# Hybrid RG-LRU / spatial-gating layer: the second sample tile's early stage is issued among the first tile's down-projection

## The chip, the cores and the metric

One Trainium2 chip, all 8 cores, each with the same program on its own data: two prompt sequences of 256 tokens (one tile of 512 columns) and half of one latent sequence (1024 of 2048 tokens, two tiles of 512 columns). The metric is the time in microseconds (us) of the slowest core; lower is better.

## The reference, cut to what matters

```python
def mixer(h, h0_fwd, h0_bwd, p):
    z = h @ p["w_in"]
    xr, yr, u, v = jnp.split(z, [...], axis=-1)        # 512 columns each
    xc = dw_conv(xr, ...)
    hf = rglru_direction(xc, h0_fwd, ..., False)
    hb = rglru_direction(xc, h0_bwd, ..., True)
    o_lru = jax.nn.gelu(yr) * (hf + hb)
    u = jax.nn.gelu(u)
    vc = jax.nn.gelu(v).reshape(...)                   # chunks of 128 positions
    s = jnp.einsum("gpq,bnqgc->bnpgc", p["sgu_ws"], vc) + p["sgu_bs"].T[:, :, None]
    o_sgu = u * s.reshape(...)
    o = jnp.concatenate([rms_norm(o_lru, p["g_lru"]), rms_norm(o_sgu, p["g_sgu"])], axis=-1)
    return o @ p["w_out"], hf[:, -1], hb[:, 0]

def layer(x, mod, h0_fwd, h0_bwd, p, grid):
    sh1, sc1, g1, sh2, sc2, g2 = jnp.split(mod, N_MOD, axis=-1)   # mod = silu(c) @ w_ada + b_ada
    h = rms_norm(x, p["norm1"]) * (1 + sc1) + sh1
    o, hf, hb = mixer(h, h0_fwd, h0_bwd, p)
    x = x + g1 * o
    h = rms_norm(x, p["norm2"]) * (1 + sc2) + sh2
    x = x + g2 * conv_ffn(h, p, grid)                  # up, conv of width 3, silu(g) * val, down
    return x, hf, hb
```
The outputs are the final RMS norm of x for prompt and sample, and the prompt's final RG-LRU states.

## The kernel before, in words

Activations lie feature-major: 1024 features are 8 blocks of 128 partitions, a tile has 512 token columns. f32 tiles are slots of `S`, bf16 tiles slots of `H`, the recurrence's inputs and outputs are in `A`. The residual input x of a tile takes slots XT = 0 to 7 of `S`; there is one such place, so the three tiles of the program (prompt, sample tile 0, sample tile 1) use it one after the other. `load_x` (line 340) fills it with one DMA on SP's queue, and the tile's result leaves from it by one DMA (line 613).

Every engine runs its instructions in the order in which the Python code emits them; `Prog` derives the semaphore waits from the named slots. Weights come through a ring of `NSLOT` = 6 slots: `wload` takes the next unit and issues, on POOL's queue, all units up to four ahead, each of which waits until the products that used its slot are done. All matmuls are recorded on line 218, ScalarE (ACT) activations on 226, VectorE (DVE) scalar_tensor_tensor on 229 and tensor_tensor on 233.

A tile goes through these stages:
- `phase_b1` (489): y-projection, 4 output blocks of 8 products each; ACT gelu, DVE product with the recurrence's output, ACT square. `b1_finish` (506) norms the result: 4 products with ones, ACT Ln and Exp, 4 DVE operations.
- `phase_b2` (512): `load_x`; the u-projection (4 blocks of 8 products, ACT gelu); the v-projection (64 products of 256 columns, ACT gelu); `after_v`, which is `b1_finish` for the sample tiles; the spatial gating (SGU: 16 small products, 8 DVE operations, squares, norm, 4 DVE operations); the out-projection (8 blocks of 8 products, each followed by a DVE operation that adds x); the second norm; the FFN's up-projection (24 steps, tag "f"); its down-projection (8 blocks of 24 products, tag "d", each followed by a DVE operation into x); final norm and store.

The generators `yield` so that `interleave(main, side, rate)` can mix two of them: after every yield of `main` the side is advanced by `rate` steps. The prompt's `phase_b2` is mixed so with `sample_front`, which computes conv and recurrence of the sample tiles in 48 steps: a conv step is one ACT operation, 4 DVE operations and a DVE cast; a gate step is 4 products, 6 ACT operations and 2 DVE ones; a square-root step is 4 ACT operations; a scan step is 6 DVE operations (and two copies); the last two steps are 4 DVE additions each. They come in this order: conv of tile 3 (steps 1 to 4), then backward gates of tile 3 merged with the conv of tile 2 (5 gates, 6 conv, 7 gates, 8 conv, 9 square roots, 10 conv, 11 scan, 12 conv, 13 scan), and so on; 42 to 46 are the backward direction of tile 0 (gates, gates, square roots, scan, scan), 47 and 48 the additions. The rate is 3 per untagged yield, and `phase_b2` yields after each u block, each v block, the SGU and each out-projection block. Four hooks, two after u block 1 and two after u block 3, load the later modulation weights (`wada`, four units of the ring each) and multiply them; each ends with two small DVE additions into `modT`. Then the two sample tiles follow one after the other, each `phase_b1` and `phase_b2` to the end.

```python
    interleave(phase_b2(xp_d, 0, True, H2, 1, 256, yp_d, 0, mod_hooks), sample_front(), {None: 3.0, "f": 0.0, "d": 6.0})
    for t in range(2):
        drain(phase_b1(HK + 8 * t, ..., finish=False))
        drain(phase_b2(xs_d, t * T, True, HK + 8 * t, 0, 64, ys_d, t * T, after_v=b1_finish))
```

Of the kernel before, what the change touches and what calls it, by code (L numbers as in the profile page):

```python
# [131 lines left out]
def _build(wsched):  # L132
# [8 lines left out]
    xs_d = dram("xs", [D, 2048])  # L141
    xp_d = dram("xp", [D, 512])
# [10 lines left out]
    ys_d = dram("ys", [D, 1024], kind="ExternalOutput")  # L153
    yp_d = dram("yp", [D, 512], kind="ExternalOutput")
# [7 lines left out]
    pp = sb("pp", [128, NPP])  # L162
# [6 lines left out]
    wsT = sb("wsT", [128, 4, 128], BF16)  # L169
# [27 lines left out]
    H2 = 24  # L197
# [3 lines left out]
    def pcol(name, i=0):  # L201
        c = _off[name] + i
        return pp[:, c:c + 1]
# [13 lines left out]
    def mm(out, lhsT, rhs, start, stop, reads, writes):  # L217
        P.op("pe", lambda e: e.matmul(out, lhsT=lhsT, rhs=rhs, start=start, stop=stop), reads, writes)  # L218

    def act(out, in_, func, reads, writes, bias=None, scale=None):  # L220
        kw = {}
        if bias is not None:
            kw["bias"] = bias
        if scale is not None:
            kw["scale"] = scale
        P.op("act", lambda e: e.activation(out=out, in_=in_, func=func, **kw), reads, writes)  # L226

    def stt(out, in0, scalar, in1, op0, op1, reads, writes):
        P.op("dve", lambda e: e.scalar_tensor_tensor(out=out, in0=in0, scalar=scalar, in1=in1, op0=op0, op1=op1),  # L229
             reads, writes)  # L230
# [14 lines left out]
    def psq(out, in_, reads, writes):  # L245
        act(out, in_, AF.Square, reads, writes)
# [21 lines left out]
    def drain(g):  # L268
        for _ in g:
            pass  # L270

    def interleave(main, side, rate):
        acc = 0.0
        ds = False
        for tag in main:
            acc += rate.get(tag, rate[None])
            while acc >= 1.0 and not ds:
                acc -= 1.0
                try:
                    next(side)  # L280
                except StopIteration:
                    ds = True
        for _ in side:
            pass
# [44 lines left out]
    def mod2keys(v):  # L329
        return [("mod", v, 2 * u0) for (u0, u1) in MOD2]  # L330
# [7 lines left out]
    def load_x(src_d, col0, xb=None):  # L338
        xb = XT if xb is None else xb
        P.op("sp", lambda e: e.dma_start(out=S[:, xb:xb + 8, :],  # L340
                                         in_=src_d.rearrange("(k p) t -> p k t", p=128)[:, :, col0:col0 + T]),
             (), [("S", xb + k) for k in range(8)], dma=("xload", xb))

    def rstd_bank(sq0, nk, dim):
        b0 = sbank()
        for k in range(nk):
            mm(ps[:, b0, :], ones_bf[:], H[:, sq0 + k, :], k == 0, k == nk - 1, ["ones_bf", ("H", sq0 + k)], [("ps", b0)])
        act(ps[:, b0, :], ps[:, b0, :], AF.Ln, [("ps", b0), "pp"], [("ps", b0)], bias=pcol("eps"), scale=1.0 / dim)
        act(ps[:, b0, :], ps[:, b0, :], AF.Exp, [("ps", b0)], [("ps", b0)], scale=-0.5)
        return b0  # L350
# [135 lines left out]
                    post_fn(c, dst, okeys)  # L486
            yield

    def phase_b1(hslot, hs_fn, hs_keys_fn, finish=True):
        slots = [None, None]  # L490
        for m in range(4):
            if m % 2 == 0:
                slots[m // 2] = wload(win_d[2 + m // 2], 2048)

            def evac(b, m=m):
                gy = GY + (m % 2)
                act(S[:, gy, :], ps[:, b, :], AF.Gelu_apprx_tanh, [("ps", b)], [("S", gy)])
                tt(S[:, OL + m, :], S[:, gy, :], hs_fn(m), ALU.mult, [("S", gy)] + hs_keys_fn(m), [("S", OL + m)])
                psq(H[:, SQ + m, :], S[:, OL + m, :], [("S", OL + m)], [("H", SQ + m)])
            proj_in(slots, hslot, m, evac)  # L500
            yield
        if finish:
            b1_finish()
        yield

    def b1_finish():
        rb_l = rstd_bank(SQ, 4, 512.0)
        for m in range(4):
            stt(H[:, OO + m, :], S[:, OL + m, :], pcol("glru", m), ps[:, rb_l, :], ALU.mult, ALU.mult,
                [("S", OL + m), ("ps", rb_l), "pp"], [("H", OO + m)])  # L510

    def phase_b2(x_src, x_col0, reload_x, hslot, v, rowlen, y_d, y_col0, hooks=(), after_v=None):
        hooks = list(hooks)
        """everything after o_lru: SGU branch, out-proj, residual, FFN, final norm, store. generator."""
        g1 = modT[:, 16:24, :]
        sh2 = modT[:, 24:32, :]
        g2 = modT[:, 40:48, :]
        mk = mod2keys(v)
        if reload_x:
            load_x(x_src, x_col0)  # L520
        slots = [None, None]
        for m in range(4):
            if m % 2 == 0:
                slots[m // 2] = wload(win_d[4 + m // 2], 2048)

            def evac(b, m=m):
                act(S[:, GU + m, :], ps[:, b, :], AF.Gelu_apprx_tanh, [("ps", b)], [("S", GU + m)])
            proj_in(slots, hslot, m, evac)
            if m % 2 == 1:
                for _ in range(2):  # L530
                    if hooks:
                        hooks.pop(0)()
            yield
        slots = [wload(win_d[6], 2048), wload(win_d[7], 2048)]
        for n in range(4):
            b = bank()
            for hf_ in range(2):
                s = slots[hf_]
                for k in range(8):
                    mm(ps[:, b, hf_ * 256:hf_ * 256 + 256], H[:, hslot + k, n * 128:n * 128 + 128],  # L540
                       wring[:, s, k * 256:k * 256 + 256], k == 0, k == 7, [("w", s), ("H", hslot + k)], [("ps", b)])
            act(H[:, GV + n, :], ps[:, b, :], AF.Gelu_apprx_tanh, [("ps", b)], [("H", GV + n)])
            yield
        if after_v is not None:
            after_v()
        for g in range(4):
            b = bank()
            for n in range(4):
                mm(ps[:, b, n * 128:n * 128 + 128], H[:, GV + n, g * 128:g * 128 + 128], wsT[:, g, :], True, True,
                   [("H", GV + n), "wsT"], [("ps", b)])  # L550
            tt(S[:, OS + g, :].rearrange("p (n q) -> p n q", q=128), ps[:, b, :].rearrange("p (n q) -> p n q", q=128),
               bsbc[:, g, :].unsqueeze(1).to_broadcast([128, 4, 128]), ALU.add, [("ps", b), "bsbc"], [("S", OS + g)])
            tt(S[:, OS + g, :], S[:, OS + g, :], S[:, GU + g, :], ALU.mult, [("S", OS + g), ("S", GU + g)], [("S", OS + g)])
            psq(H[:, SQ + 4 + g, :], S[:, OS + g, :], [("S", OS + g)], [("H", SQ + 4 + g)])
        rb_s = rstd_bank(SQ + 4, 4, 512.0)
        for m in range(4):
            stt(H[:, OO + 4 + m, :], S[:, OS + m, :], pcol("gsgu", m), ps[:, rb_s, :], ALU.mult, ALU.mult,
                [("S", OS + m), ("ps", rb_s), "pp"], [("H", OO + 4 + m)])
        yield
        for m in range(8):  # L560
            if m % 2 == 0:
                s = wload(wout_d[m // 2], 2048)
            b = bank()
            for k in range(8):
                mm(ps[:, b, :], wring[:, s, k * 256 + (m % 2) * 128:k * 256 + (m % 2) * 128 + 128], H[:, OO + k, :],
                   k == 0, k == 7, [("w", s), ("H", OO + k)], [("ps", b)])
            stt(S[:, XT + m, :], ps[:, b, :], g1[:, m, v:v + 1], S[:, XT + m, :], ALU.mult, ALU.add,
                [("ps", b), ("S", XT + m)] + mk, [("S", XT + m)])
            yield
# [54 lines left out]
    def acols(t):  # L624
        return slice(2 + t * T, 2 + (t + 1) * T)
# [89 lines left out]
                _w2calc()  # L715
        return h
    mod_hooks = [_mk_hook(i) for i in range(4)]
    interleave(phase_b2(xp_d, 0, True, H2, 1, 256, yp_d, 0, mod_hooks), sample_front(), {None: 3.0, "f": 0.0, "d": 6.0})

    for t in range(2):  # L720
        drain(phase_b1(HK + 8 * t, lambda m, t=t: A[:, m, acols(t)], lambda m, t=t: [("A", m, t)], finish=False))
        drain(phase_b2(xs_d, t * T, True, HK + 8 * t, 0, 64, ys_d, t * T, after_v=b1_finish))

    if dry:
        es.close()
# [118 lines left out]
```

How the kernel before makes its waits and increments, by code:

```python
            def body(e, mine=mine, ename=ename):  # L102
                waited = {}
                for o in mine:
                    tg = {}
                    for d in o.waits:
                        k, v = target(d)
                        if v > tg.get(k, 0):
                            tg[k] = v
                    for k, v in tg.items():
                        if waited.get(k, 0) < v:
                            e.wait_ge(sems[k], v)
                            waited[k] = v
                    ins = o.emit(e)
                    if o.signal:
                        key = ("dma", o.dma) if o.dma is not None else ("eng", o.eng)
                        ins.then_inc(sems[key], 16 if o.dma is not None else 1)
                if ename == "sp":
                    for k in final_wait_keys:
                        kk = ("dma", k)
                        if kk in totals:
                            e.wait_ge(sems[kk], totals[kk])
```

## Time and profile before

| | us |
|---|---|
| median of the 2 runs shown | 993.16 (992.77 to 993.55) |
| the profiled execution's own time | 995.19 |
| its span on its slowest core (core 3; the cores lie between 985.5 and 993.6) | 993.6 |
| TensorE matmul (PE) busy | 667.0 (67%) |
| VectorE (DVE) busy | 581.9 (59%) |
| ScalarE (ACT) busy | 456.3 (46%) |

The span is measured from the first to the last instruction of the slowest core of one execution. Times in the rows are us from its start. A timeline row gives start, duration, engine, line, operation, out<-in, how many instructions it merges and, in brackets, how long the engine was idle before it and what ended that.

### The profile page before, as it was taken

How to read it: one execution, taken by the hardware profiler on the slowest of the kernel's cores; microseconds unless marked ns; L12 is line 12 of the kernel's file. 1: busy time of each engine (PE TensorE's matmuls, PEld its weight loads, DVE VectorE, ACT ScalarE, POOL GpSimd, SP SyncE). 2: the span in 40 equal slices, each digit the busy share in tenths (PEclk: the TensorE clock that was granted, in tenths of full speed). 3: DMA queues.
4: the chain of work that ended last, by engine and by line, in shares of the span. 5: the costliest groups of instructions: out<-in, count | busy, mean ns of one | idle time of the engine just before them, and what ended most of it. 6: DMA issues, size and time to landing. Idle time of an engine off the chain costs nothing.

```text
span 993.6 us, 10993 instructions; the slowest of 8 cores (985.5 to 993.6 us)
## 1 busy us (share of the span) xinstructions
PE 667.0 (67%) x3080; PEld 284.7 (29%) x3080; DVE 581.9 (59%) x868; ACT 456.3 (46%) x682; POOL 95.4 (10%) x184
## 2 busy tenths in 40 slices
PE   0252425666442133629997995799979957999893
PEld 0110101112222011204443443244434432444341
DVE  3037842223659879868997134489971344899712
ACT  1245644555647376845453044464530545555302
POOL 1100000001110000001111210011111100111110
PEclk9995755667657566759999997899999978899997
DMA  8690243224993011107985999479868995789672
GB/s 158 122 162 15 43 115 123 101 81 71 163 175 63 0 21 22 32 11 123 152 142 94 136 168 237 94 126 151 129 105 142 172 223 99 122 141 150 100 126 85
DMA packets 37852, 111.65 MB, mean 112 GB/s; under 512 B 3361, under 2 KB 3617, under 8 KB 37794
## 3 DMA queue, kind: packets, MB, share of 16 engines
q0 software_dynamic: 25920, 87.70, 54.8%
q1 hardware_dynamic: 11874, 23.26, 7.2%
q8 instruction: 27, 0.44, 0.2%
q14 instruction: 31, 0.25, 0.1%
HBM read 192.33 MB, written 6.30 MB: 200 GB/s over the span
## 4 chain that ended last, share of the span: by engine, by line
PE 47%; DVE 23%; DMA 12%; issue 8%; ACT 8%; DVEq 1%; ACTq 0%; SPq 0%; POOL 0%; POOLq 0%
PE psum_all L218 47%; DVE sb_S L229 15%; DMA sb_wring<-wada 5%; DMA sb_S<-xp 3%; ACT sb_H L226 3%; DMA sb_S<-xs 3%; DVE sb_S L233 2%; ACT psum_all L226 2%; DVE sb_A L481 1%; ACT sb_S L226 1%; ACT L226 1%; DVE sb_S L481 1%; DVE sb_H L229 1%; DVE sb_A L477 1%; DVEq L112 1%
## 5 line engine op out<-in xcount | busy, mean ns | idle before, releaser
L218 PE MATMUL psum_all<-sb_H,sb_wring 128*128 128x512 bf16 x2272 | 558.4, 404 | 65.4 <-ACT sb_H L226 36.2
L218 PEld LDWEIGHTS psum_all<-sb_H,sb_wring 128*128 128x128 bf16 x2272 | 229.6, 102 | 391.8 <-issue 166.5
L229 DVE SCALAR_TENSOR_TENSOR sb_S<-psum_all,sb_pp,sb_S 128x504 f32<-128x504 f32 (+1 forms) x288 | 207.6, 741 | 26.6 <-ACT sb_S L226 10.9
L226 ACT ACTIVATE sb_H<-sb_S 128x512 bf16<-128x512 f32 x112 | 64.1, 621 | 261.4 <-PE psum_all L218 109.5
L218 PE MATMUL psum_all<-sb_H,sb_ones_bf 128*128 128x512 bf16 x112 | 44.6, 465 | 121.5 <-ACT sb_H L226 119.4
L226 ACT ACTIVATE sb_S<-psum_all,sb_pp 128x512 f32<-128x512 f32 x144 | 105.1, 766 | 14.7 <-PE psum_all L218 14.3
L229 DVE SCALAR_TENSOR_TENSOR sb_S<-psum_all,sb_modT,sb_S 128x512 f32<-128x512 f32 x48 | 35.9, 749 | 118.6 <-PE psum_all L218 116.4
L226 ACT ACTIVATE sb_S<-sb_S 128x512 f32<-128x512 f32 x72 | 45.4, 630 | 116.9 <-DVE sb_S L229 116.8
L229 DVE SCALAR_TENSOR_TENSOR sb_S<-sb_S,sb_w,psum_all 128x512 f32<-128x512 f32 x64 | 45.0, 744 | 76.5 <-ACT sb_H L226 63.2
L229 DVE SCALAR_TENSOR_TENSOR sb_S<-sb_A,sb_pp,sb_S 128x512 f32<-128x512 f32 (+1 forms) x96 | 63.5, 661 | 33.8 <-ACT sb_S L226 25.5
L253 POOL DMA_DIRECT2D sb_wring<-wup x72 | 38.0, 528 | 410.3 <-PE psum_all L218 409.9
L218 PE MATMUL psum_all<-sb_H,sb_gw 128*128 128x512 bf16 x64 | 27.7, 548 | 71.4 <-DVE sb_H L427 37.5
L226 ACT ACT_TABLE_LOAD x40 | 51.3, 1283 | 21.6 <-PE psum_all L218 8.4
L218 PEld LDWEIGHTS psum_all<-sb_H,sb_ones_bf 128*128 128x128 bf16 x112 | 11.2, 100 | 153.5 <-issue 148.9
L226 ACT ACTIVATE sb_H<-sb_S,sb_modT 128x512 bf16<-128x512 f32 x64 | 44.0, 723 | 23.8 <-DVE sb_S L229 23.8
L233 DVE TENSOR_TENSOR sb_H<-sb_S 128x512 bf16<-128x512 f32 x72 | 49.9, 692 | 8.4 <-ACT sb_S L226 1.3
L229 DVE SCALAR_TENSOR_TENSOR sb_S<-sb_S 128x512 f32<-128x512 f32 x64 | 43.8, 684 | 6.4 <-DVE sb_S L229 2.8
L253 POOL DMA_DIRECT2D sb_wring<-wdn x48 | 25.3, 528 | 138.2 <-PE psum_all L218 138.2
L229 DVE SCALAR_TENSOR_TENSOR sb_H<-sb_S,sb_pp,psum_all 128x512 bf16<-128x512 f32 x24 | 16.3, 742 | 34.0 <-ACT psum_all L226 34.0
L218 PE MATMUL psum_all<-sb_csil,sb_wring 128*128 128x2 bf16 x384 | 12.3, 165 | 34.5 <-DMA sb_wring<-wada 34.5
L253 POOL DMA_DIRECT2D sb_wring<-wada x24 | 12.8, 543 | 229.5 <-PE psum_all L218 229.2
L233 DVE TENSOR_TENSOR sb_S<-sb_S 128x512 f32<-128x512 f32 x44 | 29.0, 687 | 8.0 <-ACT sb_S L226 6.8
(57 smaller groups left out, 359.0 us busy)
## 6 DMA issues: line engine op xcount, KB each, us to landing
sb_wring<-wup POOLq DMA_DIRECT2D x72, 512.0 KB, 6.4
sb_wring<-wdn POOLq DMA_DIRECT2D x48, 384.0 KB, 5.9
sb_wring<-wada POOLq DMA_DIRECT2D x24, 512.0 KB, 13.7
sb_S<-xs SPq DMA_DIRECT2D x6, 2048.0 KB, 9.8
sb_wring<-win POOLq DMA_DIRECT2D x22, 512.0 KB, 9.6
sb_wring<-wout POOLq DMA_DIRECT2D x12, 512.0 KB, 10.3
sb_S<-xp SPq DMA_DIRECT2D x2, 2048.0 KB, 21.9
ys<-sb_S SPq DMA_DIRECT2D x2, 2048.0 KB, 16.2
```

Of the source, the lines that this page charges most:

```text
L112: e.wait_ge(sems[k], v)
L218: P.op("pe", lambda e: e.matmul(out, lhsT=lhsT, rhs=rhs, start=start, stop=stop), reads, writes)
L226: P.op("act", lambda e: e.activation(out=out, in_=in_, func=func, **kw), reads, writes)
L229: P.op("dve", lambda e: e.scalar_tensor_tensor(out=out, in0=in0, scalar=scalar, in1=in1, op0=op0, op1=op1), reads, writes)
L233: P.op("dve", lambda e: e.tensor_tensor(out=out, in0=in0, in1=in1, op=op), reads, writes)
L253: P.op("pool", lambda e: e.dma_start(out=wring[:, s, 0:nel], in_=src_ap), (), [("w", s)], dma=("w", s))
L477: P.op("dve", lambda e, dst=dst, a_=AS_ + i, b_=TI_ + i, tc=tc, ln=ln, ini=ini: e.tensor_tensor_scan(out=dst[:, tc:tc + ln], data0=S[:, a_ ...
L481: P.op("dve", lambda e, dst=dst, a_=AS_ + i, b_=TI_ + i, tc=tc, ln=ln, ini=ini: e.tensor_tensor_scan(out=dst[:, tc:tc + ln][:, ::-1], data ...
```

## The change

Three things are changed.

1. `phase_b2` is split in two. `_b2_early` holds the u- and v-projections and the SGU; `_b2_late` the out-projection and all that follows. `load_x` stands between them. A dictionary `L` names the slots for squares, v and the normed outputs, so that tile 1 can use others (`L1`) than tile 0's FFN does.
2. The early stages yield less often: `phase_b1` and the u-projection after every second block, the v-projection once after its four blocks. The prompt's mixing rate goes from 3 to 4 per untagged yield.
3. Tile 0 is run up to its first down-projection block. The seven remaining blocks are then mixed, one step after each, with tile 1's `phase_b1` and `_b2_early`; then come tile 0's final norm and store, then tile 1's `load_x` and `_b2_late`.

The diff, cut to its core (the rest renames slots to `L[...]`):

```diff
-    def phase_b1(hslot, hs_fn, hs_keys_fn, finish=True):
+    LDEF = {"SQ": SQ, "GV": GV, "OO": OO}
+
+    def phase_b1(hslot, hs_fn, hs_keys_fn, finish=True, L=None):
+        L = LDEF if L is None else L
...
-                psq(H[:, SQ + m, :], S[:, OL + m, :], [("S", OL + m)], [("H", SQ + m)])
+                psq(H[:, L["SQ"] + m, :], S[:, OL + m, :], [("S", OL + m)], [("H", L["SQ"] + m)])
             proj_in(slots, hslot, m, evac)
-            yield
+            if m % 2 == 1:
+                yield
         if finish:
-            b1_finish()
+            b1_finish(L)
         yield
...
-    def phase_b2(x_src, x_col0, reload_x, hslot, v, rowlen, y_d, y_col0, hooks=(), after_v=None):
+    def phase_b2(x_src, x_col0, reload_x, hslot, v, rowlen, y_d, y_col0, hooks=(), after_v=None, part="all", L=None):
         hooks = list(hooks)
-        """everything after o_lru: SGU branch, out-proj, residual, FFN, final norm, store. generator."""
+        L = LDEF if L is None else L
...
+        if part != "late":
+            yield from _b2_early(hslot, hooks, after_v, L)
+        if part == "early":
+            return
         if reload_x:
             load_x(x_src, x_col0)
+        yield from _b2_late(v, rowlen, y_d, y_col0, g1, sh2, g2, mk, L)
+
+    def _b2_early(hslot, hooks, after_v, L):
         slots = [None, None]
         for m in range(4):
...
             if m % 2 == 1:
                 for _ in range(2):
                     if hooks:
                         hooks.pop(0)()
-            yield
+                yield
         slots = [wload(win_d[6], 2048), wload(win_d[7], 2048)]
         for n in range(4):
...
-            act(H[:, GV + n, :], ps[:, b, :], AF.Gelu_apprx_tanh, [("ps", b)], [("H", GV + n)])
-            yield
+            act(H[:, L["GV"] + n, :], ps[:, b, :], AF.Gelu_apprx_tanh, [("ps", b)], [("H", L["GV"] + n)])
+        yield
         if after_v is not None:
             after_v()
...
         yield
+
+    def _b2_late(v, rowlen, y_d, y_col0, g1, sh2, g2, mk, L):
         for m in range(8):
...
-    interleave(phase_b2(xp_d, 0, True, H2, 1, 256, yp_d, 0, mod_hooks), sample_front(), {None: 3.0, "f": 0.0, "d": 6.0})
-
-    for t in range(2):
-        drain(phase_b1(HK + 8 * t, lambda m, t=t: A[:, m, acols(t)], lambda m, t=t: [("A", m, t)], finish=False))
-        drain(phase_b2(xs_d, t * T, True, HK + 8 * t, 0, 64, ys_d, t * T, after_v=b1_finish))
+    interleave(phase_b2(xp_d, 0, True, H2, 1, 256, yp_d, 0, mod_hooks), sample_front(), {None: 4.0, "f": 0.0, "d": 6.0})
+
+    def hsf(t):
+        return (lambda m: A[:, m, acols(t)]), (lambda m: [("A", m, t)])
+
+    L1 = {"SQ": XCB, "GV": HK, "OO": H2}
+    f0, k0 = hsf(0)
+    f1, k1 = hsf(1)
+    drain(phase_b1(HK, f0, k0, finish=False))
+    g0 = phase_b2(xs_d, 0, True, HK, 0, 64, ys_d, 0, after_v=b1_finish)
+    for tag in g0:
+        if tag == "d":
+            break
+
+    def s1_early():
+        yield from phase_b1(HK + 8, f1, k1, finish=False, L=L1)
+        yield from phase_b2(xs_d, T, False, HK + 8, 0, 64, ys_d, T, after_v=lambda: b1_finish(L1), part="early", L=L1)
+
+    interleave(g0, s1_early(), {None: 1.0})
+    drain(phase_b2(xs_d, T, True, HK + 8, 0, 64, ys_d, T, part="late", L=L1))
```

## Rows read from the trace of the kernel before

**Rows 1.** The page's groups of instructions: the loads of ACT's function tables.
```profile
L226 ACT ACT_TABLE_LOAD x40 | 51.3, 1283 | 21.6 <-PE psum_all L218 8.4
```

**Rows 2.** Windows: stretch, length, busy us (instructions) by engine, PE clock, DMA share, GB/s.
```profile
238.40:286.10 47.70, 19.63 (x294) 11.81 (x292) 24.05 (x44) 26.35 (x35) 9.93 (x19) 0.63 1.03 165
...
286.10:346.40 60.30, 17.54 (x95) 10.46 (x95) 54.24 (x81) 29.84 (x40) 1.24 (x3) 0.61 0.35 62
...
350.70:433.70 83.00, 34.02 (x92) 10.85 (x91) 72.74 (x97) 54.35 (x76) 2.11 (x4) 0.64 0.15 26
...
752.00:765.00 13.00, 13.00 (x62) 5.84 (x60) 1.94 (x3) 0.00 (x0) 2.65 (x5) 1.00 0.93 150
...
777.40:801.40 24.00, 23.73 (x145) 13.75 (x144) 8.79 (x13) 13.13 (x21) 3.54 (x7) 1.00 1.04 189
...
801.40:816.40 15.00, 4.93 (x25) 1.71 (x21) 8.84 (x14) 6.29 (x9) 0.16 (x1) 0.70 0.82 184
```

**Rows 3.** Timeline, 238 to 300 us: prompt's u and v stages with the hooks.
```profile
242.43 3.32 DVE L229 SCALAR_TENSOR_TENSOR sb_S<-sb_A,sb_pp,sb_S 128x512 f32<-128x512 f32 x4 [12.55 <-ACT sb_S L226]
...
257.30 0.24 DVE L233 TENSOR_TENSOR sb_modT<-psum_all,sb_pp 128x8 f32<-128x8 f32 x2 [3.16 <-PE psum_all L218]
...
257.63 0.69 ACT L226 ACTIVATE sb_S<-psum_all,sb_hba 128x512 f32<-128x512 f32 x1 [12.71 <-PE psum_all L218]
...
263.94 3.32 DVE L229 SCALAR_TENSOR_TENSOR sb_S<-sb_A,sb_pp,sb_S 128x512 f32<-128x512 f32 x4 [0.58 <-ACT sb_S L226]
...
267.30 1.14 POOL L253 DMA_DIRECT2D sb_wring<-wada  x2 [9.03 <-PE psum_all L218]
...
273.16 2.56 ACT L226 ACTIVATE sb_S<-sb_S,sb_pp 128x512 f32<-128x512 f32 x4
...
285.32 0.24 DVE L233 TENSOR_TENSOR sb_modT<-psum_all,sb_pp 128x8 f32<-128x8 f32 x2 [9.37 <-PE psum_all L218]
...
286.18 3.33 DVE L229 SCALAR_TENSOR_TENSOR sb_S<-sb_A,sb_pp,sb_S 128x512 f32<-128x512 f32 x4 [0.29 <-issue]
...
293.36 0.60 ACT L226 ACTIVATE sb_H<-psum_all 128x512 bf16<-128x512 f32 x1 [14.33 <-PE psum_all L218]
```

**Rows 4.** Timeline, 405 to 450 us: end of the mixed stretch, second norm, FFN.
```profile
409.24 3.57 PE L218 MATMUL psum_all<-sb_H,sb_wring 128*128 128x512 bf16 x8 [1.16 <-ACT sb_S L226]
...
418.44 3.21 ACT L226 ACTIVATE sb_H<-sb_S 128x512 bf16<-128x512 f32 x6
...
428.16 4.88 DVE L233 TENSOR_TENSOR sb_A<-sb_A 128x512 f32<-128x512 f32 x8
...
437.98 1.41 DVE L229 SCALAR_TENSOR_TENSOR sb_S<-sb_S,sb_w,psum_all 128x512 f32<-128x512 f32 x2 [4.28 <-ACT psum_all L226]
...
444.69 5.64 PE L218 MATMUL psum_all<-sb_H,sb_wring 128*128 128x512 bf16 x15 [0.42 <-ACT sb_H L226]
```

**Rows 5.** Timeline, 777 to 833 us: from sample tile 0 to tile 1.
```profile
779.53 13.97 PE L218 MATMUL psum_all<-sb_H,sb_wring 128*128 128x512 bf16 x64
...
782.45 5.35 DVE L229 SCALAR_TENSOR_TENSOR sb_S<-sb_S,sb_pp,psum_all 128x512 f32<-128x512 f32 x8 [4.11 <-ACT psum_all L226]
...
800.32 1.03 PE L218 MATMUL psum_all<-sb_H,sb_ones_bf 128*128 128x512 bf16 x4
...
813.42 0.37 SPq L340 DMA_DIRECT2D sb_S<-xs  x1
...
814.78 0.58 ACT L226 ACTIVATE psum_all<-psum_all 128x512 f32<-128x512 f32 x1
...
821.40 1.41 DVE L229 SCALAR_TENSOR_TENSOR sb_S<-psum_all,sb_modT,sb_S 128x512 f32<-128x512 f32 x2 [3.22 <-PE psum_all L218]
...
832.24 0.75 DVE L229 SCALAR_TENSOR_TENSOR sb_S<-psum_all,sb_modT,sb_S 128x512 f32<-128x512 f32 x1 [0.98 <-PE psum_all L218]
```

**Rows 6.** DMA: the POOL queue, 787.8 to 813.5 us (packets, MB, share); both `ys` stores.
```profile
q0 software_dynamic: 825, 2.99, 72.5%
...
DMA to landing us min/median/max: 6.9/16.2/25.5
```

More of the change, by code:

```diff
@@ L498, in evac, with b1_finish @@
                 tt(S[:, OL + m, :], S[:, gy, :], hs_fn(m), ALU.mult, [("S", gy)] + hs_keys_fn(m), [("S", OL + m)])
-                psq(H[:, SQ + m, :], S[:, OL + m, :], [("S", OL + m)], [("H", SQ + m)])
+                psq(H[:, L["SQ"] + m, :], S[:, OL + m, :], [("S", OL + m)], [("H", L["SQ"] + m)])
             proj_in(slots, hslot, m, evac)
-            yield
+            if m % 2 == 1:
+                yield
         if finish:
-            b1_finish()
+            b1_finish(L)
         yield
-    def b1_finish():
-        rb_l = rstd_bank(SQ, 4, 512.0)
+    def b1_finish(L=None):
+        L = LDEF if L is None else L
+        rb_l = rstd_bank(L["SQ"], 4, 512.0)
         for m in range(4):
-            stt(H[:, OO + m, :], S[:, OL + m, :], pcol("glru", m), ps[:, rb_l, :], ALU.mult, ALU.mult,
-                [("S", OL + m), ("ps", rb_l), "pp"], [("H", OO + m)])
-    def phase_b2(x_src, x_col0, reload_x, hslot, v, rowlen, y_d, y_col0, hooks=(), after_v=None):
+            stt(H[:, L["OO"] + m, :], S[:, OL + m, :], pcol("glru", m), ps[:, rb_l, :], ALU.mult, ALU.mult,
+                [("S", OL + m), ("ps", rb_l), "pp"], [("H", L["OO"] + m)])
+    def phase_b2(x_src, x_col0, reload_x, hslot, v, rowlen, y_d, y_col0, hooks=(), after_v=None, part="all", L=None):
         hooks = list(hooks)
+        L = LDEF if L is None else L
         g1 = modT[:, 16:24, :]
@@ L548, in phase_b2 @@
             for n in range(4):
-                mm(ps[:, b, n * 128:n * 128 + 128], H[:, GV + n, g * 128:g * 128 + 128], wsT[:, g, :], True, True,
-                   [("H", GV + n), "wsT"], [("ps", b)])
+                mm(ps[:, b, n * 128:n * 128 + 128], H[:, L["GV"] + n, g * 128:g * 128 + 128], wsT[:, g, :], True, True,
+                   [("H", L["GV"] + n), "wsT"], [("ps", b)])
             tt(S[:, OS + g, :].rearrange("p (n q) -> p n q", q=128), ps[:, b, :].rearrange("p (n q) -> p n q", q=128),
@@ L553, in phase_b2 @@
             tt(S[:, OS + g, :], S[:, OS + g, :], S[:, GU + g, :], ALU.mult, [("S", OS + g), ("S", GU + g)], [("S", OS + g)])
-            psq(H[:, SQ + 4 + g, :], S[:, OS + g, :], [("S", OS + g)], [("H", SQ + 4 + g)])
-        rb_s = rstd_bank(SQ + 4, 4, 512.0)
+            psq(H[:, L["SQ"] + 4 + g, :], S[:, OS + g, :], [("S", OS + g)], [("H", L["SQ"] + 4 + g)])
+        rb_s = rstd_bank(L["SQ"] + 4, 4, 512.0)
         for m in range(4):
-            stt(H[:, OO + 4 + m, :], S[:, OS + m, :], pcol("gsgu", m), ps[:, rb_s, :], ALU.mult, ALU.mult,
-                [("S", OS + m), ("ps", rb_s), "pp"], [("H", OO + 4 + m)])
+            stt(H[:, L["OO"] + 4 + m, :], S[:, OS + m, :], pcol("gsgu", m), ps[:, rb_s, :], ALU.mult, ALU.mult,
+                [("S", OS + m), ("ps", rb_s), "pp"], [("H", L["OO"] + 4 + m)])
         yield
+    def _b2_late(v, rowlen, y_d, y_col0, g1, sh2, g2, mk, L):
         for m in range(8):
@@ L564, in phase_b2 @@
             for k in range(8):
-                mm(ps[:, b, :], wring[:, s, k * 256 + (m % 2) * 128:k * 256 + (m % 2) * 128 + 128], H[:, OO + k, :],
-                   k == 0, k == 7, [("w", s), ("H", OO + k)], [("ps", b)])
+                mm(ps[:, b, :], wring[:, s, k * 256 + (m % 2) * 128:k * 256 + (m % 2) * 128 + 128], H[:, L["OO"] + k, :],
+                   k == 0, k == 7, [("w", s), ("H", L["OO"] + k)], [("ps", b)])
             stt(S[:, XT + m, :], ps[:, b, :], g1[:, m, v:v + 1], S[:, XT + m, :], ALU.mult, ALU.add,
```

## The prediction

> **What bounds the kernel now.** I read the spans of the cores first (within 1% of each other, so one core speaks for all), then the page's table of slices, then windows by stage, then the timeline at the two places that the change reorders.
>
> The windows [rows 2] show three regimes. From 238 to 286 us the DMA engines are full (share 1.03) with the modulation weights, and DVE is busy for 24.05 of 47.70 us. From 286 to 434 us DVE is the bound: 54.24 of 60.30 and 72.74 of 83.00 us busy, and most of the rest is the gap of about 0.08 us between its instructions. In a down-projection (752 to 765 us) PE is busy all the time, and so it is in the y-, u- and v-projections behind it (777.4 to 801.4: 23.73 of 24.00 us). Between 801.4 and 816.4 PE is busy for only 4.93 of 15.00 us: norm, SGU and norm follow each other over ACT, DVE and PE.
>
> **Part 1: rate 4 and fewer yields in the prompt's mixed stretch.** Count steps. Before, nine yields at rate 3 stand ahead of the out-projection (27 steps), of which 3 steps are emitted ahead of hook 1's additions and 9 ahead of hook 3's. After, there are four yields (16 steps): none ahead of hook 1, 4 ahead of hook 3. DVE takes its work in order, so what is emitted behind a hook's additions can't start before that hook's weights have landed.
>
> Hook 1's additions come at 257.30 and hook 3's at 285.32, after a wait of 9.37 us [rows 3]. The DMA engines are full until then, so I take both times as they are. Before, conv steps run from 242.43 on, and at 286.18 DVE starts step 10. After, conv steps 1 to 4 run from about 257.5, at 3.32 us and a cast of 0.43, 3.75 each: 15.0 us, done by 272.5. Then DVE waits for hook 3, and steps 5 to 9 are all still to do. Their DVE work is two conv steps (7.5 us) and four products of 0.61 us (2.4 us; eight DVE operations of that kind take 4.88 in [rows 4]): 9.9 us that lay under the DMA before and now stands behind it.
>
> There is more, since their ACT work is behind hook 3 too: the gates' products stand behind the hook's on PE. Before, ACT's first gate operation (257.63) was 6.3 us ahead of the conv that follows (263.94) [rows 3]. After, the first gate operation comes at about 285.8, so step 6 starts at 292.1 and ends at 295.9. Then come two products, 1.2 us (step 7), and step 8, which ends at 301. In the meantime ACT has finished the gates and step 8's first operation at 297. Then it has the four gelus of v (0.60 each, or 2.1 us in a row), the four square roots (2.56 [rows 3]), a table load ahead of each kind (1.28 [rows 1]) and step 10's first operation (0.8): 8.0 us. So step 10 starts at 305.0 in place of 286.18: **18.8 us late**. From there on DVE has the same work as before.
>
> At the end something is won. Before, the last out-projection block's DVE operation stands behind the additions of steps 47 and 48 (428.16 and 4.88 us), and then DVE waits 4.28 us for the norm's chain [rows 4]. After, rate 4 puts that operation ahead of steps 45 to 48 (two scan steps and eight additions, about 16 us of DVE), which hide the chain. I take 4.3 us off: **+14.5 us** for this part. Bounds: 9.9 - 4.3 = +5.6 if ACT's delay is filled with other work; 18.8 + 4.3 = +23 if the chain isn't hidden and one more wait of that size appears. I take 14.5 since each link has its own row.
>
> **Part 2: tile 1's early stage in tile 0's down-projection.** The seven side steps are y blocks 0 and 1, y 2 and 3, an empty one, u 0 and 1, u 2 and 3, v, and norm with SGU. They follow down blocks 1 to 7, so the SGU stands behind the *last* block. What moves into the mix is PE work, 20.8 us (779.53 to 800.32 [rows 5]), into a stretch in which PE has no time free: 62 products in 13.0 us are 210 ns each, 512 columns at one a cycle of the 2.4 GHz level. So PE needs the sum either way. The only gain is the small wait between the stages: before, the last down product ends at about 777.4, where the window of [rows 2] begins; after, at about 798.3, and the norm's products start there and not at 800.32: -2.0 us. ACT's and DVE's work of the early stage (13.13 and 8.79 us in 24 [rows 2]) was hidden under PE and still is. The SGU chain isn't overlapped by anything new.
>
> The Trainium skill, page Perfetto Trace Analysis, section Identifying the Most-Contended Engine, says that matmul busy time misjudges the headroom of TensorE and names the busy share of weight loads as one better measure. That share is 5.84 of 13.00 us [rows 2], which would speak for room in the down-projection. The same page's section Optimization Strategy says that interleaving regimes with different bounds may help; by these two the stage would hide, and that is the third rival below. The 210 ns per product say the opposite: both regimes are bound by PE.
>
> What is lost is the cover of the store and the reload. XT is one place: tile 1's x can't be loaded before tile 0's result has left. Before, final norm and store run under the early stage: final-norm operations from 782.45 to 787.8, store, load issued at 813.42, first out-projection result added at 821.40 [rows 5]. After, all of this stands behind the SGU in every queue:
> - The SGU norm's last ACT operation, 814.78 + 0.58 before, comes 2.0 us earlier: 813.4. Then 8 squares of 0.535 [rows 4] to 817.7, the sum, Ln and Exp (2.1 us) to 819.8, 8 DVE operations (5.35) to 825.2, and the store is issued.
> - The store: 6.9 us alone, 25.5 beside weights [rows 6]. In the latter stretch the POOL queue moved 2.99 MB, 5.7 units of 0.524 MB, in 72.5% of 25.7 us: 3.27 us of all engines per unit. After, the out-projection starts at 818.3 and frees a slot every second block; PSUM has six banks for it, so it gets six blocks done before it must wait for x, and three units are issued beside the store. 6.9 - 1.0 + 3 x 3.27 = 15.7 us: it lands at 840.9. Ends: 6.9 and 25.5.
> - The load: 813.42 to 821.40, 8.0 us: 848.9.
> - Blocks 0 to 5 are added from 848.9 on. Block 6 needs the first bank, 849.7. PE has idled for 18 us and runs at half clock: 8 products take 3.4 us (3.57 in [rows 4]). Two blocks: 856.5, the last addition at 856.8, against 832.24 [rows 5].
>
> From there (second norm, FFN, final norm, store) all is as before: **+24.6 us**. Bounds by the store: +15.8 and +34.4.
>
> SP's queue holds nothing else that is late: the store waits for the final norm, the load behind it for the store. POOL's queue keeps its order of units within the mix; down and early stage use a unit per byte at one pace (384 KB in 12 products of 512 columns, 512 KB in 16), so the ring doesn't run short.
>
> **Part 3: the split and the slots** move no work for the prompt and tile 0: 0 us. The prompt's and tile 0's reload depend only on earlier users of XT, which `_b2_early` doesn't touch, so they are issued when they were.
>
> **Sum.** 14.5 + 24.6 = 39.1 us on the profiled execution: 993.6 + 39.1 = 1032.7 of span, and its own time 995.19 becomes 1034.3. That execution is 2.0 us above the median of the runs shown, which gives 1032.3. I predict **1033 us**.
>
> **Rivals.**
> 1. *The modulation weights land sooner.* POOL idles 9.03 us until 267.30 because PE was held up [rows 3]; after, no gate products stand between the hooks. If hook 3 ended those 9.0 us earlier, part 1 would be +5.5 and the time 1024. For it: that wait. Against it: a DMA share of 1.03 around it, so units were queued all along.
> 2. *The store meets more weights than three units* and takes 25.5 us as before: part 2 is +34.4, the time 1042. For it: the same transfer did so before. Against it: PE stops asking for weights when its banks are full.
> 3. *The down-projection has room, and the early stage hides in it* (not slower by what can be measured). Its price is up to -20.8 us in place of nothing, so 39.1 - 20.8 = +18.3: 1011. It decides from the point where a product in the mix takes less than 210 ns of PE. Only with part 1 at its lower bound would it come near the old time (1002). For it: the weight-load share; against it: the rate of a column a cycle.
> 4. *The overlap is not where its name says*: if the SGU step fell ahead of the last block, its 15 us would hide under 5.2 us of products, and the sum be about 5 less, 1028. My count of yields speaks against it. It lies within the forecast's range.
>
> **How the numbers follow.** Forecast (with rival 4) 0.62, rival 1 0.15, rival 2 0.10, rival 3 0.08, anything else 0.05. The likeliest one's own range is 1018 to 1046; with the lower bounds of both parts (5.6 + 15.8 = 21.4, so 1015), rival 3, and the store's upper end with part 1 a little over its value, 1012 to 1048. Within 2%, about what a measurement of this kernel can tell from no change, is up to 1013: from the forecast 0.02, from rival 1 0.03, from rival 3 0.05: 0.10. Faster by more: 0.02 of rival 3 and 0.01 of the rest, 0.03. Slower: 0.87.
>
> **What would show it.** Right: in the profile after, DVE busy for less than 20 us (now 24.05) between 238 and 286 us; the prompt's FFN starting near 459 us (before 444.7 [rows 4]); products at about 213 ns through the mix; the `ys` store issued some 27 us behind the last down product; the load behind it; PE idle for about 18 us in the out-projection, ended by the DMA of x. Wrong: an out-projection that isn't stopped by x, or fewer us from the first down product to the SGU than the sum of both stages.

## The result and the profile after

The changed kernel takes 1035.88 us in the median (11 runs), the one before 993.98 us beside it (10 runs): a ratio of 1.0406, with an interval from 1.0385 to 1.0427. That is 40.4 us more on 993.98; forecast were 39.1 us more and 1033 us. Some executions, of either kernel, run some per cent longer with the cores of one die at a lower granted clock (0.74 for 0.82 in one of them), and each ratio in this text leaves them out, so it can differ a little from the quotient of the medians.

The page of the changed kernel, its span and first part (share of the span, instructions):

```profile
span 1033.0 us, 10950 instructions; the slowest of 8 cores (1020.9 to 1033.0 us)
...
PE 671.5 (65%) x3080; PEld 284.8 (28%) x3080; DVE 581.0 (56%) x868; ACT 447.7 (43%) x675; POOL 95.3 (9%) x184
```

PE and DVE are busy as long as before within 5 us, as the table ahead of the prediction gives it. ACT is busy for 8.6 us less: its function tables are loaded 33 times in place of 40, at 1.28 us each. So nearly all of the loss is idle time, and it has to be found by stages. Windows of the changed kernel (columns as in [rows 2]):

```profile
238.30:282.80 44.50, 14.19 (x274) 9.76 (x273) 14.08 (x26) 4.90 (x8) 8.97 (x17) 0.57 0.99 160
...
760.00:798.00 38.00, 38.00 (x178) 17.22 (x177) 5.94 (x9) 8.36 (x13) 7.23 (x14) 1.00 0.93 146
...
811.00:826.00 15.00, 4.28 (x25) 1.69 (x23) 8.64 (x13) 6.24 (x10) 0.53 (x1) 0.73 0.58 105
...
831.00:841.60 10.60, 10.60 (x48) 4.56 (x46) 5.36 (x8) 1.25 (x2) 1.06 (x2) 0.98 0.49 69
...
841.70:863.00 21.30, 0.00 (x1) 0.04 (x2) 0.90 (x2) 0.06 (x1) 0.53 (x1) 0.58 0.82 236
```

The first row answers to the first of [rows 2]: while the modulation weights come in, DVE is busy for 14.08 us. Before, cut at the same two events (hook 0's first product and hook 3's additions, 241.22 to 285.30), it was 23.53 us. The second lies in the mix of down-projection and early stage: 178 products in 38.00 us are 213 ns each, PE is busy throughout at full clock. The third is the SGU's chain, 4.28 of 15.00 us of PE, as 4.93 before. The fourth holds the first six blocks of the out-projection. The fifth has no match before: 21.3 us in which PE does nothing.

**The prompt's stretch.** Timeline of the changed kernel (its profiled core reaches the hooks 2.9 us earlier than the one of before, by hook 0's first product, 238.30 in place of 241.22):

```profile
253.97 0.24 DVE L233 TENSOR_TENSOR sb_modT<-psum_all,sb_pp 128x8 f32<-128x8 f32 x2 [12.97 <-PE psum_all L218]
...
254.12 3.31 DVE L229 SCALAR_TENSOR_TENSOR sb_S<-sb_A,sb_pp,sb_S 128x512 f32<-128x512 f32 x4
...
282.83 0.24 DVE L233 TENSOR_TENSOR sb_modT<-psum_all,sb_pp 128x8 f32<-128x8 f32 x2 [12.57 <-PE psum_all L218]
...
283.16 0.69 ACT L226 ACTIVATE sb_S<-psum_all,sb_hba 128x512 f32<-128x512 f32 x1 [19.75 <-PE psum_all L218]
...
289.48 3.33 DVE L229 SCALAR_TENSOR_TENSOR sb_S<-sb_A,sb_pp,sb_S 128x512 f32<-128x512 f32 x4 [0.59 <-ACT sb_S L226]
...
302.24 0.75 DVE L229 SCALAR_TENSOR_TENSOR sb_S<-sb_A,sb_pp,sb_S 128x512 f32<-128x512 f32 x1 [3.94 <-ACT sb_S L226]
...
442.37 4.88 DVE L233 TENSOR_TENSOR sb_A<-sb_A 128x512 f32<-128x512 f32 x8
...
447.16 1.40 DVE L229 SCALAR_TENSOR_TENSOR sb_S<-sb_S,sb_w,psum_all 128x512 f32<-128x512 f32 x2
...
453.88 21.32 PE L218 MATMUL psum_all<-sb_H,sb_wring 128*128 128x512 bf16 x85 [0.43 <-ACT sb_H L226]
```

Hook 1's additions (253.97) are directly ahead of the first conv step (254.12), which started at 242.43 before [rows 3]. Hook 3's come at 282.83, DVE having waited 12.57 us; the first gate operation of ACT follows at 283.16, the conv of step 6 at 289.48, and step 10 at 302.24, after another wait of 3.94 us for ACT. Before, step 10 was there at 286.18, 283.3 in this core's time, so it is now 19.0 us late. The additions of steps 47 and 48 (442.37) are now directly followed by the second norm (447.16), which in [rows 4] stood 9.82 us behind their start. From hook 3 to the FFN's unbroken products (453.88) it is 171.1 us, against 159.4 before (285.32 to 444.69): **+11.7 us**.

**From tile 0 to tile 1.** Timeline of the changed kernel:

```profile
811.01 1.03 PE L218 MATMUL psum_all<-sb_H,sb_ones_bf 128*128 128x512 bf16 x4
...
825.97 4.26 ACT L226 ACTIVATE sb_H<-sb_S 128x512 bf16<-128x512 f32 x8
...
832.50 5.36 DVE L229 SCALAR_TENSOR_TENSOR sb_S<-sb_S,sb_pp,psum_all 128x512 f32<-128x512 f32 x8 [3.61 <-ACT psum_all L226]
...
837.93 0.38 SPq L627 DMA_DIRECT2D ys<-sb_S  x1
...
854.22 0.37 SPq L340 DMA_DIRECT2D sb_S<-xs  x1
...
862.10 4.04 DVE L229 SCALAR_TENSOR_TENSOR sb_S<-psum_all,sb_modT,sb_S 128x512 f32<-128x512 f32 x6 [24.24 <-DMA sb_S<-xs]
...
863.00 6.55 PE L218 MATMUL psum_all<-sb_H,sb_wring 128*128 128x512 bf16 x16 [21.39 <-DVE sb_S L229]
...
869.65 0.75 DVE L229 SCALAR_TENSOR_TENSOR sb_S<-psum_all,sb_modT,sb_S 128x512 f32<-128x512 f32 x1 [2.23 <-PE psum_all L218]
```

The chain can be read from top to bottom: last down product and first norm product at 811.01; the final norm's squares only behind the SGU (825.97); its DVE operations (832.50); the store (837.93); the load of x, 16.3 us later (854.22); the first additions at 862.10, DVE having waited 24.24 us for that DMA; PE at 863.00, having waited 21.39 us for DVE to free a bank; the last addition at 869.65. From 811.01 it is 58.6 us, against 31.9 before (800.32 to 832.24 [rows 5]): **+26.7 us**.

Here are the DMA queues between store and load (POOL's weights, then SP's store; columns as in [rows 6]):

```profile
q0 software_dynamic: 393, 1.41, 53.7%
...
q1 hardware_dynamic: 1040, 2.10, 39.2%
```

Weights of 1.41 MB, 2.7 units of 0.524 MB, took 53.7% of the 16.3 us, which is 8.8 us or 3.25 us per unit; [rows 6] gave 3.27.

The remaining pieces are small. They begin or end with PE's unbroken run at tile 0's first down blocks, before and after (timelines of PE):

```profile
739.19 38.28 PE L218 MATMUL psum_all<-sb_H,sb_wring 128*128 128x512 bf16 x169 [3.42 <-DVE sb_H L233]
...
751.25 47.76 PE L218 MATMUL psum_all<-sb_H,sb_wring 128*128 128x512 bf16 x209 [3.41 <-DVE sb_H L233]
```

The stretch between the two places, from the prompt's FFN to this run, is 2.9 us longer (444.69 to 739.19 before, 453.88 to 751.25 after), the mix 1.4 us shorter (739.19 to 800.32, 751.25 to 811.01), the last stage 1.9 us longer, the start 2.9 us earlier. With 11.7 + 0.4 us for the prompt (0.4 lies ahead of hook 3) and 26.7 that makes 39.3 us, the whole of what the two spans differ by.

### The profile page after: what moved, and what is told of

It reads as the page before. It is cut to its first block, busy times and chain, and to the rows that moved or that the text cites. A ratio compares the mean times of both kernels' runs of the same rounds, so it can differ in the third digit from the quotient of the medians.

```text
span 1033.0 us, 10950 instructions; the slowest of 8 cores (1020.9 to 1033.0 us)
## 1 busy us (share of the span) xinstructions
PE 671.5 (65%) x3080; PEld 284.8 (28%) x3080; DVE 581.0 (56%) x868; ACT 447.7 (43%) x675; POOL 95.3 (9%) x184
## 4 chain that ended last, share of the span: by engine, by line
PE 46%; DVE 23%; DMA 13%; ACT 9%; issue 8%; DVEq 1%; ACTq 0%; SPq 0%; POOL 0%; POOLq 0%
PE psum_all L218 46%; DVE sb_S L229 15%; ACT sb_H L226 3%; DMA sb_S<-xs 3%; DMA sb_S<-xp 3%; DMA sb_wring<-wada 3%; ACT sb_S L226 2%; DVE sb_S L233 2%; DMA ys<-sb_S 2%; ACT psum_all L226 2%; DMA sb_wring<-win 2%; ACT L226 1%; DVE sb_S L481 1%; DVE sb_A L481 1%; DVE sb_H L229 1%
## 5 line engine op out<-in xcount | busy, mean ns | idle before, releaser
L218 PE MATMUL psum_all<-sb_H,sb_ones_bf 128*128 128x512 bf16 x112 | 47.7, 493 | 120.4 <-ACT sb_H L226 119.3
L226 ACT ACTIVATE sb_S<-psum_all,sb_pp 128x512 f32<-128x512 f32 x144 | 104.8, 767 | 17.5 <-PE psum_all L218 17.1
L226 ACT ACTIVATE sb_H<-sb_S,sb_modT 128x512 bf16<-128x512 f32 x64 | 44.1, 724 | 31.2 <-DVE sb_S L229 31.0
L226 ACT ACT_TABLE_LOAD x33 | 42.3, 1283 | 32.2 <-PE psum_all L218 24.5
L226 ACT ACTIVATE sb_S<-sb_S,sb_lamh 128x512 f32<-128x512 f32 x32 | 26.1, 814 | 32.7 <-DVE sb_A L477 14.6
L253 POOL DMA_DIRECT2D sb_wring<-wdn x48 | 25.3, 528 | 138.1 <-PE psum_all L218 138.1
L218 PEld LDWEIGHTS psum_all<-sb_H,sb_gw 128*128 128x128 bf16 x64 | 7.3, 117 | 109.4 <-issue 108.2
```

Source lines behind the costliest of these rows:

```text
L253: P.op("pool", lambda e: e.dma_start(out=wring[:, s, 0:nel], in_=src_ap), (), [("w", s)], dma=("w", s))
```

## The experiments

The theory was that the two losses are independent: steps emitted behind the hooks, and a store and reload that lost their cover. The main rivals were that the mix itself costs, that rate 4 and coarse yields cost by themselves, and that only one of the two places matters. Each run is compared with the kernel before in the same group of runs. "Part 1" and "part 2" are those of the prediction.

**One part at a time.** First the kernel before with the yields and the rate alone:

```diff
             if m % 2 == 1:
...
-            yield
+                yield
...
-            yield
+        yield
         if after_v is not None:
...
-    interleave(..., sample_front(), {None: 3.0, "f": 0.0, "d": 6.0})
+    interleave(..., sample_front(), {None: 4.0, "f": 0.0, "d": 6.0})
```

> The kernel before with part 1 alone: coarse yields and rate 4 in the prompt's stretch, the sample tiles one after the other as before. My theory: the two losses add up and this one is about a third. Read from the two traces the prompt's FFN comes 12 us later once the different starts of the two cores are taken off, so 1006 (1003 to 1010). Rival (all of the loss is in the transition from tile to tile): 994. Rival (the modulation weights land 9 us sooner): 1000 or less.

Measured: 1010.25 us, a ratio of 1.0125 (1.0066 to 1.0184), some 12 us more. The ratio is the one expected (1006 us on the 994 of the first group are 1.012); the time itself lies just above the range given. Timeline of this run, hook 3's additions and the FFN:

```profile
284.44 0.24 DVE L233 TENSOR_TENSOR sb_modT<-psum_all,sb_pp 128x8 f32<-128x8 f32 x2 [11.79 <-PE psum_all L218]
...
455.48 5.09 PE L218 MATMUL psum_all<-sb_H,sb_wring 128*128 128x512 bf16 x11 [0.42 <-ACT sb_H L226]
```

From one to the other it is 171.0 us, as in the changed kernel (171.1). The loss is there without any mix of tiles. From tile 0 to tile 1 nothing is lost in this run: from the norm's products (812.69) to the last addition (844.53) it is 31.8 us, as before. The rival that the weights land sooner is out: hook 3's additions come 44.7 us behind hook 0's first product (239.73), 44.1 before and 44.5 in the changed kernel.

Then the changed kernel with the prompt's yields and rate of before:

```diff
-            yield from _b2_early(hslot, hooks, after_v, L)
+            yield from _b2_early(hslot, hooks, after_v, L, fine=(part == "all"))
...
-    def _b2_early(hslot, hooks, after_v, L):
+    def _b2_early(hslot, hooks, after_v, L, fine=False):
...
+            if fine or m % 2 == 1:
                 yield
...
-        yield
+            if fine:
+                yield
+        if not fine:
+            yield
...
-    interleave(..., sample_front(), {None: 4.0, "f": 0.0, "d": 6.0})
+    interleave(..., sample_front(), {None: 3.0, "f": 0.0, "d": 6.0})
```

> The changed kernel with the prompt's yields and rate 3 of before: part 2 alone. My theory: about 25 us of loss are left, 1019 (1016 to 1024), and the excesses of this run and of the one with part 1 alone add up to the whole 42 us within 4. Rival (the two parts are not independent, for instance because a later prompt shifts the stores into another traffic): the sum misses by more than 6.

Measured: 1021.93 us, a ratio of 1.0239 (1.0181 to 1.0298), some 24 us more. The store, the load and the first addition of this run (timelines of SP and DVE):

```profile
823.79 0.38 SPq L631 DMA_DIRECT2D ys<-sb_S  x1
...
839.97 0.37 SPq L340 DMA_DIRECT2D sb_S<-xs  x1
...
848.32 4.04 DVE L229 SCALAR_TENSOR_TENSOR sb_S<-psum_all,sb_modT,sb_S 128x512 f32<-128x512 f32 x6 [24.60 <-DMA sb_S<-xs]
```

Store 16.2 us, DVE's wait for x 24.60 us: the same chain as in the changed kernel. The two excesses, 1.25% and 2.39%, add up to 3.64%, against 4.06%: some 36 us, where 40.4 were measured and 42, within 4, were expected, so the expectation was met barely if at all. The three intervals leave room for the difference, so by the times additivity is shown to within about a percent and no better. The traces are sharper: in this run the prompt's stretch, from hook 3 (283.37) to the FFN (442.16), is 158.8 us, 0.6 less than before, and from the norm's products (796.90) to the last addition (855.87) it is 59.0 us, 0.3 more than in the changed kernel.

**The reload's cover.** The changed kernel, with a second place for x:

```diff
+    X1 = XC
...
+    load_x(xs_d, T, X1, [("H", HID + 12)])
...
-    drain(phase_b2(xs_d, T, True, HK + 8, 0, 64, ys_d, T, part="late", L=L1))
+    drain(phase_b2(xs_d, T, False, HK + 8, 0, 64, ys_d, T, part="late", L=L1, xb=X1))
```

(`XC` is slot 33 of `S`; `_b2_late` takes the place of x as `xb`; the list of keys makes the load wait for step 12 of tile 0's FFN, so that it doesn't meet tile 0's own load.)

> The changed kernel, with tile 1's x in eight other slots (33 to 40, which conv and recurrence leave free), loaded during tile 0's FFN, so that the out-projection needs neither tile 0's store nor a load behind it. My theory: PE's wait of 21.4 us and the two blocks at half clock go, the out-projection ends some 14 us after it starts and not 39, so 24 us less than the changed kernel: 1012 (1008 to 1016). Rival (the mix with the down-projection itself is what costs, by ring slots or PSUM banks): 1030 or more.

Measured: 1011.51 us, a ratio of 1.0134 (1.0085 to 1.0183). Norm product, out-projection and last addition of this run (timelines of PE and DVE):

```profile
813.55 1.03 PE L218 MATMUL psum_all<-sb_H,sb_ones_bf 128*128 128x512 bf16 x4
...
833.13 13.98 PE L218 MATMUL psum_all<-sb_H,sb_wring 128*128 128x512 bf16 x64
...
847.22 0.75 DVE L229 SCALAR_TENSOR_TENSOR sb_S<-psum_all,sb_modT,sb_S 128x512 f32<-128x512 f32 x1 [0.97 <-PE psum_all L218]
```

From 813.55 to 847.22 it is 33.7 us in place of 58.6: 25.0 us of the 26.7 were the reload. The 64 products of the out-projection now follow each other in 13.98 us. What is left is the loss of the prompt's stretch: from hook 3 (287.34) to the FFN (458.41) it is 171.1 us here too, and the ratio is 1.0134 against 1.0125 in the run with part 1 alone. So the mix with the down-projection neither costs nor gains anything that these two ratios, each known to some 0.5%, can tell, and the rival that the loss is its own is out.

**The steps behind the hooks.** Part 1 alone again, with the same rate and number of yields, but placed ahead of the hooks and of v:

```diff
             if m % 2 == 1:
+                yield
                 for _ in range(2):
                     if hooks:
                         hooks.pop(0)()
-                yield
+        yield
         slots = [wload(win_d[6], 2048), wload(win_d[7], 2048)]
...
-        yield
         if after_v is not None:
```

> Part 1 alone once more, with the same 16 steps ahead of the out-projection and the same rate 4, but with the three yields ahead of hooks 0 and 1, ahead of hooks 2 and 3, and ahead of the v-projection: 8 steps stand ahead of hook 2 and none of the steps 9 to 12 behind v. My theory (work emitted behind the hooks and behind v waits for the weights): the 18.8 us go, the hidden chain at the end stays won, so 985 to 992, faster than before by a little. Rival (rate 4 and coarse yields delay the out-projection or leave DVE waits by themselves): about 1006, as in the run with part 1 alone.

Measured: 991.59 us (9 runs), a ratio of 0.9938 (0.9916 to 0.9959), a little faster than before. Timelines of DVE and PE of this run:

```profile
283.55 0.24 DVE L233 TENSOR_TENSOR sb_modT<-psum_all,sb_pp 128x8 f32<-128x8 f32 x2 [3.60 <-PE psum_all L218]
...
284.40 3.33 DVE L229 SCALAR_TENSOR_TENSOR sb_S<-sb_A,sb_pp,sb_S 128x512 f32<-128x512 f32 x4
...
425.53 4.88 DVE L233 TENSOR_TENSOR sb_A<-sb_A 128x512 f32<-128x512 f32 x8
...
430.32 1.40 DVE L229 SCALAR_TENSOR_TENSOR sb_S<-sb_S,sb_w,psum_all 128x512 f32<-128x512 f32 x2
...
437.03 13.23 PE L218 MATMUL psum_all<-sb_H,sb_wring 128*128 128x512 bf16 x52 [0.42 <-ACT sb_H L226]
```

Step 10 stands directly behind hook 3 again (283.55, 284.40), and from hook 3 to the FFN it is 153.5 us: 5.9 less than before and 17.5 less than with the same rate and the yields behind the hooks. So the loss comes from the place of the yields and not from their number or the rate. The gain on before is the second norm's for the most part: it stands 4.8 us behind the start of the additions (425.53, 430.32) and not 9.82, so its chain is hidden. That takes fewer steps ahead of the out-projection and rate 4 behind it together; neither was run without the other.

**Can the overlap pay?** PE work can't hide in PE work, but the SGU's chain, 15 us of mostly ACT and DVE, can if it stands ahead of the last down blocks. This run takes part 2 alone with the second place for x (the lines of the two runs above are left out), advances tile 1 by two steps per down block, and splits the SGU's step so that PE needn't wait for its norm:

```diff
+        if not fine:
+            for _ in range(4):
+                yield
         rb_s = rstd_bank(L["SQ"] + 4, 4, 512.0)
...
-    interleave(g0, s1_early(), {None: 1.0})
+    interleave(g0, s1_early(), {None: 2.0})
```

> Part 2 alone (prompt's yields and rate 3 of before), tile 1's x in the second place as in the run with a second x, two side steps per down block in place of one, and four empty yields between the SGU's squares and its norm: the SGU stands behind block 4 and its norm behind block 6. My theory (PE work can't hide in PE work, but the SGU's chain of ACT and DVE can, once it is ahead of the last blocks): the 15 us between the last projection and the out-projection go, ratio to before 0.984 (0.980 to 0.990). Rival (PE must wait for the SGU inside the mix just as long, since it runs in order): about 1.00.

Measured: 982.48 us, a ratio of 0.9857 (0.9838 to 0.9877). Timelines of PE and (last row) DVE of this run:

```profile
740.32 31.43 PE L218 MATMUL psum_all<-sb_H,sb_wring 128*128 128x512 bf16 x137 [3.42 <-DVE sb_H L233]
...
784.62 1.06 PE L218 MATMUL psum_all<-sb_wsT,sb_H 128*128 128x128 bf16 x16
...
785.51 10.52 PE L218 MATMUL psum_all<-sb_H,sb_wring 128*128 128x512 bf16 x48
...
795.87 1.29 PE L218 MATMUL psum_all<-sb_H,sb_ones_bf 128*128 128x512 bf16 x4
...
804.41 13.97 PE L218 MATMUL psum_all<-sb_H,sb_wring 128*128 128x512 bf16 x64
...
818.22 1.67 PE L218 MATMUL psum_all<-sb_H,sb_ones_bf 128*128 128x512 bf16 x7
...
818.49 0.75 DVE L229 SCALAR_TENSOR_TENSOR sb_S<-psum_all,sb_modT,sb_S 128x512 f32<-128x512 f32 x1 [0.98 <-PE psum_all L218]
```

The SGU's products (784.62) are followed without a gap by two down blocks (48 products), then by the norm's (795.87), one more block, and the out-projection at 804.41. PE no longer stops for the SGU: from 784.6 to 797.2 it is busy for 12.50 of 12.60 us. The out-projection's 64 products, in 13.97 us, don't stop for x either. From the first down products (740.32) to the last addition (818.49) it is 78.2 us, against 93.1 before (739.19 to 832.24): 14.9 us less, the length of the SGU's chain.

Then the same at both transitions, cut to the order of the stages (tile 0's early stage in the prompt's down-projection, tile 0's x in slots 33 to 40 and tile 1's in 0 to 7):

```diff
+    interleave(gp_head(), sample_front(), {None: 3.0, "f": 0.0, "d": 6.0})
+    load_x(xs_d, 0, XC)
+    interleave(gp, early_of(0), {None: 2.0})
+    g0 = late_of(0)
+    load_x(xs_d, T, XT)
+    head(g0)
+    interleave(g0, early_of(1), {None: 2.0})
+    drain(late_of(1))
```

> The same done at both transitions: tile 0's early stage is also mixed with the prompt's down-projection, tile 0's x goes to the second place and tile 1's to the first. My theory: twice the gain of the run with the early SGU at one transition, ratio 0.968 (0.960 to 0.978). Rival (the second transition was a special case): no more than one gain, 0.984.

Measured: 966.54 us, a ratio of 0.9702 (0.9681 to 0.9722): twice the gain of one transition (2 x 1.43% = 2.86%, measured 2.98%).

Last, with the prompt's yields ahead of the hooks and rate 4 as well (the diff is that of the run with the steps ahead):

> Both transitions as in the last one, and the prompt's steps ahead of the hooks as in the run with the steps ahead (ratio 0.994 there). My theory: the gains add, ratio 0.962 (0.954 to 0.972). Rival (the prompt's gain was the hidden norm chain, which the mix of the early stage with the prompt's down-projection doesn't touch, yet something else takes it back): 0.968 as without it.

Measured: 962.97 us, a ratio of 0.9657 (0.9630 to 0.9684), the fastest of all. The gain over the one before it, 0.45%, is near the 0.62% of the yields alone, but the two intervals overlap. The traces show that the stretch keeps its gain: from hook 3 to the FFN it is 159.3 us in the run before it (284.56 to 443.88) and 152.6 in this one (286.75 to 439.39). That all of it reaches the time is likely and not shown.

## Why the prediction was right

The time, 1035.88 us for 1033, and the sum, 39.4 us of span for 39.1, are right, and the mechanism is: both parts came where they were put, and link by link as they were worked out but for one term. That the sum is right to 0.3 us is luck. Part 1 was 2.4 us less than forecast (12.1 for 14.5, with the 0.4 us ahead of hook 3), part 2 0.7 us more (26.7 - 1.4 = 25.3 for 24.6), and 1.9 us more came from places that the sum left out. The two spans are also of different cores, 3 and 1: core by core the spans of the two profiled executions differ by 30.0 to 41.7 us, 37.2 in the mean.

- *Part 1, the delay.* Step 10 was to come 18.8 us late; it came 19.0 us late, with the three waits where they were put: DVE for hook 3, then for the gates (conv of step 6 6.3 us behind the first gate operation, as forecast), then 3.94 us for gelus and square roots (forecast 305 - 301 = 4). The run with the steps ahead shows that this is the cause.
- *Part 1, what is won.* This term was too small: 4.3 us forecast, 6.9 measured. The second norm follows the additions 5.0 us sooner than before, and from step 10 to the additions it is 1.9 us less (141.98 us from 286.18 to 428.16 before, 140.13 from 302.24 to 442.37 after). The forecast put DVE's work in this stretch down as the same. The work is, but DVE's shorter waits for ACT and PE in it (all but 4.3 us for the SGU's norm, in both) came to 5.2 us before and to 3.1 after. So part 1 came to some 12 us and not 14.5.
- *Part 2, PE against PE.* 213 ns per product in the mix, and a stage that is as long as the sum of both, less 1.4 us (forecast 2.0). The third rival, room in the down-projection, is out. The weight-load share that spoke for it was 17.22 of 38.00 us in the mix; the products' 213 ns for 512 columns at full clock were the better sign here. That share is one of the two measures by which the Trainium skill, page Perfetto Trace Analysis, section Identifying the Most-Contended Engine, would judge the headroom of TensorE.
- *Part 2, the chain.* From the norm's products to the store 26.9 us, forecast 26.9; store 16.3 us, forecast 15.7, and not the 25.5 us of the second rival (the forecast took three units of weights beside it and 1.0 us off, for which it shows no row; there were 2.7 units, which without the 1.0 us make the same 15.7); load to first addition 7.9, forecast 8.0; blocks 6 and 7 6.55 us at half clock (granted clock 0.55 from 863.0 to 869.7), forecast 6.8. In sum 58.6 us, forecast 58.5. PE idled longer than the 18 us forecast (21.4), because the first six blocks were done after 10.9 us (48 products from 830.75) and not after some 13; that moved no end.
- *Not in the sum:* 2.9 us between the two places. Part of it is the prompt's store, which took 26.3 us (24.5 before), so that tile 0's additions waited 4.02 us for their x (2.23 before); the rest of it was not traced. And 1.9 us in the last stage, where the up-projection's first products run at half clock (a mean granted clock of 0.54 from 875.0 to 885.5); full clock comes at 886, 11 us behind their start, and before it came after 7.4 us (837.6 to 845.0). Against them stands the start, 2.9 us earlier by the two cores' own times.

## What to carry to other kernels

Before a stage is overlapped with another, look which engine bounds each: here both were PE's, and a product per 213 ns leaves nothing to hide in; what could be hidden was the chain of small operations at the stage's end, once it stood ahead of the last blocks with its norm split off (the split wasn't run by itself). A stage that is moved takes its cover away from what ran under it: list those (here a store and a reload through one buffer, 25 us), and give the buffer a second place first. Where engines run in order, a yield behind a wait for weights and one ahead of it are different programs: with the same rate and the same number of yields, the kernel lost 12 us with them in one place and gained 6 in the other.

## What the runs showed of the hardware that was not expected

Not expected was the pace of the out-projection behind the SGU. Its first row here is of before, the two others are of the changed kernel (timelines of PE):

```profile
816.36 15.77 PE L218 MATMUL psum_all<-sb_H,sb_wring 128*128 128x512 bf16 x60 [0.72 <-DVE sb_H L229]
...
826.74 4.22 PE L218 MATMUL psum_all<-sb_H,sb_ones_bf 128*128 128x512 bf16 x8 [2.11 <-ACT sb_H L226]
...
830.75 10.86 PE L218 MATMUL psum_all<-sb_H,sb_wring 128*128 128x512 bf16 x48
```

Before, these 60 products took 263 ns each: the granted clock was 0.50 from 816.36 to 821.0 and rose to full then, behind some 14 of them. After, the out-projection comes behind eight products of the final norm, during which the granted clock is 0.50 (826.7 to 830.7); it is full from 831.5 on, so that only the first two of the 48 products run at half clock, and they take 226 ns each. So the clock rose 0.8 us after the large products began, and before it took 4.6 us. No run varies the norm's products alone, so that they are the reason is not shown.

The kernel before took 993.98, 999.27 and 996.62 us in the median of the three groups of runs, so ratios were taken within a group only.
